# Modulation panels multiplied in pairs behind four projection blocks

### Which function is being tuned?

```python
def adaln(cond, w_mod, b_mod):
    m = jnp.einsum('nd,de->ne', jax.nn.silu(cond), w_mod) + b_mod
    return jnp.split(m[:, None, :], 6, axis=-1)
...
    h = rmsnorm(x, p['g_pre1']) * (1 + scale1) + shift1
    out, k, v = token_mixer(h, p, lam, lam_init, rope, ctx_kv)
    x = x + gate1 * rmsnorm(out, p['g_post1'])
    h = rmsnorm(x, p['g_pre2']) * (1 + scale2) + shift2
    x = x + gate2 * rmsnorm(hier_moe(h, p), p['g_post2'])
```

### What does the change do?

Panels 0 and 1 are both multiplied behind block 3, panels 2 and 3 behind 6, 4 and 5 behind 9, 6 and 7 behind 12. In the ring, a step's splits and VectorE's quarters now stand ahead of its panels. VectorE's quarters of columns 8 and 9, and the last splits of the first convolution weight, move to other steps; the row of columns 4 to 7 is finished in step 13 in place of step 11.

```diff
--- before.py
+++ after.py
@@ -172,12 +172,13 @@
 
         BY_GROUP = (4, 5, 6, 7)
         BY_ROWS = (8, 9)
-        GROUP_AT = {g: g - 3 for g in range(3, 3 + KC)}
-        ROWS = {5: ((8, 0),), 7: ((8, 1),), 9: ((8, 2),), 10: ((8, 3),), 11: ((9, 0),), 12: ((9, 1), (9, 2)), 13: ((9, 3),)}
+        GROUP_AT = {3: (0, 1), 6: (2, 3), 9: (4, 5), 12: (6, 7)}
+        LAST_GROUP = max(GROUP_AT)
+        ROWS = {5: ((8, 0),), 6: ((8, 1),), 7: ((8, 2),), 8: ((8, 3),), 10: ((9, 0),), 11: ((9, 1),), 13: ((9, 2), (9, 3))}
         SPLITS = {2: quarters("in", 1, 0, 1), 3: quarters("in", 1, 1, 3), 4: quarters("in", 1, 3, 4)}
         for i in range(4):
             SPLITS[5 + i] = quarters("in", 2, i, i + 1)
-            SPLITS[10 + i] = quarters("conv", 0, i, i + 1)
+        SPLITS.update({10: quarters("conv", 0, 0, 1), 11: quarters("conv", 0, 1, 2), 13: quarters("conv", 0, 2, 4)})
         STEP_SPLITS = {}
         for item, steps in ((("conv", 1), (0, 1, 3, 4)), (("conv", 2), (5, 6, 8, 9)), (("conv", 3), (10, 11, 13, 14)),
                             (("o", 0), (14, 15, 15, 16)), (("o", 1), (17, 17, 18, 18))):
@@ -185,9 +186,9 @@
                 STEP_SPLITS.setdefault(u, []).extend(quarters(*item, r, r + 1))
         ring = quarters("in", 0)
         for g in range(2, 3 * TB):
-            ring += [("pair", GROUP_AT[g], r) for r in range(2)] if g in GROUP_AT else []
             ring += SPLITS.get(g, [])
             ring += [("mod", c, r) for c, r in ROWS.get(g, ())]
+            ring += [("pair", k, r) for k in GROUP_AT.get(g, ()) for r in range(2)]
         for u in sorted(STEP_SPLITS):
             ring += STEP_SPLITS[u]
         at_ring = {item: q for q, item in enumerate(ring)}
@@ -1364,7 +1365,7 @@
                     split_lo(item)
                 for c, r in ROWS.get(g, ()):
                     mod_rows_add(c, r)
-                if g - 1 == 2 + KC:
+                if g - 1 == LAST_GROUP:
                     group_row()
             def qk_lo(h):
                 dve.wait_ge(S["qkT"], 2 * TB + 1 + 3 * (h + 1))
@@ -1896,8 +1897,8 @@
                 ins.then_inc(S["z_mm"], 1)
             for g in range(3, 3 * TB):
                 z_rows(g)
-                if g in GROUP_AT:
-                    mod_group(GROUP_AT[g])
+                for k in GROUP_AT.get(g, ()):
+                    mod_group(k)
                 if g == 3:
                     transpose_rows(0)
                     transpose_rows(1)
```

### Where does the old version spend its time?

The page is one execution under the profiler, slowest core; times in us unless marked ns, Lnnn a source line. Parts: engine busy times, 40 slices in busy tenths (PEclk is TensorE's granted clock), DMA queues, the critical chain, the costliest instruction groups (busy, mean ns, idle before and its releaser), DMA issues.

```text
span 661.8 us, 11049 instructions
## 1 busy us (share of the span) xinstructions
PE 637.2 (96%) x3570; PEld 524.5 (79%) x3570; DVE 509.4 (77%) x750; ACT 403.0 (61%) x628; POOL 116.0 (18%) x183
## 2 busy tenths in 40 slices
PE   3999999999999999999999999999999999999993
PEld 0577767889999999888787888888888888888872
DVE  2667566757575766776679899898989999899995
ACT  5552113345555564763347498888888888888873
POOL 2042000166000000100014700000000000280341
PEclk9999999999999999999999999999999999999998
DMA  9975777549211135496398999999999999999776
GB/s 328 386 260 181 267 251 247 168 125 352 64 49 56 57 105 155 133 329 209 128 313 299 381 416 418 420 420 420 420 420 420 420 420 418 412 404 377 299 266 158
DMA packets 77275, 188.18 MB, mean 284 GB/s; under 512 B 7959, under 2 KB 29516, under 8 KB 77236
## 3 DMA queue, kind: packets, MB, share of 16 engines
q1 hardware_dynamic: 65120, 152.07, 61.9%
q0 software_dynamic: 7520, 22.49, 10.0%
q10 hardware_dynamic: 4598, 13.15, 4.9%
HBM read 166.13 MB, written 21.54 MB: 284 GB/s over the span
## 4 chain that ended last, share of the span: by engine, by line
PE 85%; DVE 5%; DMA 3%; SPq 2%; ACT 2%; issue 1%; POOL 1%; ACTq 0%; POOLq 0%; DVEq 0%
PE ps L2183 23%; PE ps L2203 12%; PE ps L1894 10%; PE ps L1918 8%; PE ps L1950 7%; PE ps L1922 5%; PE ps L1994 3%; PE ps L1971 3%; PE ps L1827 2%; PE ps L1985 2%; PE ps L2159 2%; SPq L471 2%; PE ps L1792 1%; PE ps L2220 1%; DMA qkv_mem<-in_w_mod 1%
## 5 line engine op out<-in xcount | busy, mean ns | idle before, releaser
L2183 PE MATMUL ps<-split_ring,split_rows 128*128 128x512 f32 x714 | 167.2, 392 | 0.4 <-DVE split_rows L1612 0.2
L1529 DVE TENSOR_TENSOR split_ring<-qkv_mem,split_ring 128x1024 fp32r<-128x1024 f32 x123 | 142.9, 1224 | 21.5 <-ACT split_ring L993 21.5
L2183 PEld LDWEIGHTS ps<-split_ring,split_rows 128*128 128x128 f32 x714 | 132.7, 188 | 28.8 <-DVE split_ring L1529 0.8
L993 ACT CAST split_ring<-qkv_mem 128x1024 fp32r<-128x1024 f32 x123 | 120.1, 1052 | 9.3 <-ACT catT_mem L1098 9.3
L1918 PE MATMUL ps<-split_rows,split_ring 128*128 128x384 f32 x288 | 87.1, 349 | 0.0
L2203 PE MATMUL ps<-split_ring,split_rows 128*128 128x512 f32 x360 | 86.4, 395 | 0.0
L2203 PEld LDWEIGHTS ps<-split_ring,split_rows 128*128 128x128 f32 x360 | 66.6, 188 | 13.7
L1922 PE MATMUL ps<-split_rows,split_ring 128*128 128x256 f32 x288 | 77.0, 280 | 0.0
L1529 DVE TENSOR_TENSOR split_ring<-raw_ring,split_ring 128x1024 fp32r<-128x1024 f32 x64 | 74.3, 1222 | 0.0
L1894 PE MATMUL ps<-split_ring,split_rows 128*128 128x512 f32 x288 | 68.0, 393 | 0.0
L993 ACT CAST split_ring<-raw_ring 128x1024 fp32r<-128x1024 f32 x64 | 62.4, 1047 | 1.1 <-DMA raw_ring<-in_w_exp_up 1.1
(11 more groups left out here) (372 smaller groups left out, 896.0 us busy)
## 6 DMA issues: line engine op xcount, KB each, us to landing
qkv_mem<-in_w_exp_gate SPq DMA_DIRECT2D x64, 512.0 KB, 8.3
qkv_mem<-in_w_exp_up SPq DMA_DIRECT2D x60, 512.0 KB, 7.1
raw_ring<-in_w_exp_down SPq DMA_DIRECT2D x60, 512.0 KB, 8.1
raw_ring<-in_w_mod SPq DMA_DIRECT2D x26, 512.0 KB, 4.6
qkv_mem<-in_w_mod SPq DMA_DIRECT2D x32, 256.0 KB, 7.1
expert_rows<-catT_mem ACTq DMA_DIRECT2D x14, 512.0 KB, 6.5
expert_rows<-work POOLq DMA_DIRECT2D x26, 256.0 KB, 5.9
raw_ring<-in_w_in SPq DMA_DIRECT2D x12, 512.0 KB, 6.3
```

What stands on the lines that cost most here:

```text
L993: nc.scalar.copy(moe_split(tile, j, r, 0), moe_raw(tile, j, r)).then_inc(S["hi"], 1)
L1529: tt(moe_split(tile, j, r, 1), moe_raw(tile, j, r), moe_split(tile, j, r, 0).bitcast(F32), ALU.subtract).then_inc(S["lo"], 1)
L2183: ins = mm(ps[:, j, :], rows[:, s, k * P:(k + 1) * P], moe_split(tile, j, k // 2, m)[:, (k % 2) * N:(k % 2 + 1) * N], start=(k == 0 and s ...
```

### How long did it take before?

| what | value |
|---|---|
| median of 3 runs | 665.61 us (663.93 to 666.72) |
| profiled execution, its own time | 663.63 us |
| span of the profile | 661.8 us |
| TensorE (PE) busy | 637.2 us, 96% |
| VectorE (DVE) busy | 509.4 us, 77% |
| ScalarE (ACT) busy | 403.0 us, 61% |
| TensorE busy, 62 to 113 us of the span | 51.00 of 51.00 us |
| VectorE busy, 62 to 113 us | 29.53 of 51.00 us |
| granted TensorE clock, share of full, 0 to 590 us | 1.00 in every stretch |
| chain that ended last, share of TensorE | 85% |

### Did it help?

Run time went up by 1.9%.

The changed kernel takes 675.77 us (median of 6 runs, 674.79 to 679.57) against 663.82 us for the kernel before (6 runs): a ratio of 1.0187, 95% interval 1.0167 to 1.0207, so 12 us slower. The profiled span grew from 661.8 to 673.0 us.

What follows compares the result with a forecast made beforehand. TensorE was taken to bound the kernel where the change acts (49 to 129 us). Losses of 4.1, 3.9 and 1 us less 1.2 saved gave 7.8, less a little for sooner loads: 673.0 us, range 667.5 to 678.

Steps and rivals of the forecast that it cites:

- The wait behind block 3: Behind block 3, panel 1's last half lands near 60.4 us, its slots freed after rotary work: a stall of some 4.1 us.
- The wait behind block 6: Behind block 6, rotary work, split, quarter and load take about 11.5 us, TensorE is ready at about 7.6: another 3.9.
- The first scores: In step 13, VectorE's two quarters push the first scores' operands back by some 1 us.
- The saving: Multiplying panels two by two halves entries and exits: an estimated 0.3 us a pair, 1.2 us in all.
- Behind blocks 9 and 12: At the pairs behind blocks 9 and 12, VectorE's quarters are done in time; no stall was counted.
- Nothing gives it back: After the late stretches TensorE is nearly always busy, so the lost time is not recovered.
- The way to the other side: Loads land in 2 to 3 us, VectorE runs ahead, only saved entries count: 664.2 us; chance within 0.5% 0.14, faster 0.06.

### Why was the prediction right, and where its sizes were off?

The forecast was slower, 673.0 us with 667.5 to 678; measured were 675.77 us. The forecast added its loss to a median of 665.61 us, from three runs; six runs gave 663.82. So it reckoned with a loss of 7.4 us and the loss was 12.0, and that the two times lie only 2.8 us apart is in part luck of that base. The direction and the main cause are the ones that it named. When two panels are multiplied back to back, the second one's weights must pass a ring of four slots whose entries VectorE frees late, and TensorE, which had no slack in this stage, stands still. It is shown by the run that left the pairs, the ring and every matmul as in the change and only let VectorE do its splits and quarters ahead of its rotary work in steps 3 and 6 (with one rounding of ScalarE moved ahead to feed it), and the operands of the first scores ahead of the quarters in step 13: 665.02 us against 664.49 for the kernel before, 1.0012 of it (0.9995 to 1.0029), where the change stood at 1.0187.

- **The wait behind block 3**, put at 4.1 us, cost 7.5 (block 3 to block 5 took 22.13 instead of 14.87 us, and the pair saves 0.27). This is the mis-sized term, and it explains most of the miss. The mechanism was right: with the two splits put ahead of the rotary work the kernel fell from 675.8 to 670.4 us. Three parts were too small. The load landed later than reckoned: the last half at 61.8 us, 5.5 us after its issue, instead of 60.4 us; 0.5 of these 1.4 us are only a later start of the whole block. The prediction had no term for the clock: after 2.3 us of idle time the granted clock fell to 0.50 until about 65.8 us, so the last half panel took 1.92 us and the eight transposes 1.97 instead of 1.09. With the wait filled by matmuls whose result nobody reads, this stretch took 20.53 us; the clock's share is so 1.6 us or a little more. And the half panel behind the wait, put at 0.5 us, takes 1.05 us even at the full clock.
- **The wait behind block 6**, put at 3.9 us, cost 3.4 (3.08 plus the pair's saving). The chain was the one described: rotary work, split, quarter, then a load, which took 3.7 us where 4.9 were reckoned, landing at 87.7 us. What was missed is that this wait is no separate item. Multiplying panel 3 one block later took this wait away and still left the kernel at 675.5 us, because the chain through VectorE met TensorE again behind blocks 8 and 9. What helped was to free the slots sooner (667.0 us with VectorE's splits and quarters first in steps 3 and 6) or to multiply panel 1 one block later as well (666.9 us, with two of the four pairs taken apart).
- **The first scores**, which wait for two of VectorE's quarters in step 13, put at 1 us: they came 1.07 us later relative to the convolution. With their operands ahead of these quarters the wait went, and the kernel fell from 667.0 to 665.0 us.
- **The saving** of entries and exits by four pairs, put at 1.2 us, is about 0.95: 0.27 at block 9, where nothing waits, the same assumed at blocks 3 and 6, and 0.14 at block 12.
- **Behind blocks 9 and 12** no wait was expected and none came: the sixteen matmuls of each pair ran in 1.92 and 1.93 us.
- **Nothing gives it back**, and so it was: 11.5 us late at the first scores, 11.2 at the end.
- **The way to the other side**, loads landing in 2 to 3 us as a lone transfer would, did not occur: the last loads of the two late panels took 5.5 and 3.7 us. No run shows 2 to 3 us for a 512 KB load of a panel or quarter, the fastest took 3.4 us; 2.4 us was the median of the ring's 128 KB loads. And the time given for this way, 664.2 us, should read 664.4 (665.61 less 1.2).

The sum by the trace: 7.5 + 3.4 + 1.1 - 0.95, with 0.5 from the stage ahead of block 3 and -0.3 behind the first scores, is 11.2 us, the difference of the two spans.

The Trainium skill, in "TensorE: Matmul & The Clock Gate", section "What's actually happening", says that recent activity of the engine sets its clock and that on one core there are two levels, 1.2 and 2.4 GHz. The trace agrees: windows of the changed kernel read 1.00 or 0.50, and values between (0.57, 0.86) only where a stretch holds a change.

### What carries over to other kernels?

Joining two uses of a ring doubles the number of slots needed at one moment, so ask of each slot who frees it and what stands ahead of that instruction on its engine; the saving (0.27 us a pair here) is to be compared with what a late load costs (7.5 and 3.4 us here). The order of instructions on the engine that frees slots matters as much as the place where the data is used: with VectorE's splits and quarter ahead of its rotary work the kernel took 667.0 us with all four pairs kept; using both late panels one block later gave 666.9 us but took two pairs apart, and using only the second one later gained nothing (675.5 us). When a chain of engines is late, one wait taken away may come back at the next meeting, so judge by the kernel's time and not by the wait that is gone.

The Trainium skill's rule in "DMA: Bandwidth & Descriptors", section "Rules for kernel authors", is to issue a transfer early and wait for it late. This case shows its first half: the load of panel 1's last half took 5.4 us and, issued at 51.8 us because VectorE's splits came first, held TensorE up by about 1 us (block 3 to block 5 in 15.98 instead of 14.87 us); in the changed kernel it took 5.5 us and, issued at 56.3 us, cost 7.3 (22.13 us).

### What did the runs show of the hardware that was not expected?

An idle stretch of TensorE of about 2 us did not always have the same consequence. Behind block 6 the changed kernel sat idle for 2.24 us and its clock stayed at 1.00, some 20 us after it had been at 0.50; in the run with VectorE's splits first in step 3 alone (670.4 us) 2.08 us at the same place were followed by a clock of 0.65 on average for 4 us, and in the run whose wait behind block 3 was filled with matmuls (679.7 us) 1.87 us by 0.53 for 3 us. Ahead of the first scores 1.7 us idle were followed by 0.72 over 6 us with panels 1 and 3 one block later (666.9 us), and by 1.00 with VectorE's splits and quarter first in steps 3 and 6 (667.0 us). Where the clock fell, it fell only once TensorE was working again: 0.2 us after the wait behind block 3, 1.1 us after the two behind block 6 and 1.4 us after the last. What decides it was not settled here. Its price was about 1.6 us in the stretch around block 3 and as much around block 6, so taking away one slow stretch can call up another.
